# A two-layer-norm encoder trunk on eight cores: last down products regrouped by output tile, layer norms kept in PSUM, first output tile finished by ScalarE and GpSimd

## The edit

The down products of slices 18 to 21 come after the last up product. For these four, TensorE first makes row tile 0's part of all four slices, then row tile 1's first half of columns for all four, then its second half. Four hidden slices are held in place of three. Each half is signalled, and VectorE adds the residual and takes the statistics half by half. Sums, statistics and the centring of both norms read and write PSUM in place of SBUF. Row tile 0 is scaled by ScalarE and its shift added by GpSimd, in parts of 256 and 768 columns; row tile 1 stays with VectorE. Four stores replace three. The arithmetic is otherwise the same.

```diff
-HID = 3
+HID = 4
+KEEP = 4
@@ places
-    hid_hi = m.at(R_WXL + 20544, "hidden_hi", [HID, OWN], F32R)
-    hid_lo = m.at(R_WXL + 23616, "hidden_lo", [HID, OWN], F32R)
+    hid_hi = m.at(R_LRU + 2 * KD * Q * 4, "hidden_hi", [HID, OWN], F32R)
+    hid_lo = m.at(R_LRU + 2 * KD * Q * 4 + HID * OWN * 4, "hidden_lo", [HID, OWN], F32R)
...
+    FIRST_PARTS = [slice(0, 256), slice(256, D)]
@@ stores
+            for at, ready, n, t in ((FIRST_PARTS[0], y0_ready, 1, 0), (bass.ts(0, D // 2), y_ready, 1, 1),
+                                    (bass.ts(1, D // 2), y_ready, 2, 1), (FIRST_PARTS[1], y0_ready, 2, 0)):
+                sp.wait_ge(ready, n)
+                sp.dma_start(out[bass.ts(t, P), at], RES[t][:, at]).then_inc(out_stored, 16)
@@ GpSimd, end
+            def shift_first(part):
+                at = FIRST_PARTS[part]
+                pool.wait_ge(scaled, part + 1)
+                g.tensor_tensor(out=RES[0][:, at], in0=RES[0][:, at], in1=shift2[:, at], op=ALU.add
+                                ).then_inc(y0_ready, 1)
+
+            pool.wait_ge(var2, 1)
+            root_var(P, 0).then_inc(rstd2, 1)
+            shift_first(0)
+            pool.wait_ge(var2, 2)
+            root_var(P, 1).then_inc(rstd2, 1)
+            shift_first(1)
@@ ScalarE, end
+            act.wait_ge(rstd2, 1)
+            act.wait_ge(centred, 1)
+            for at in FIRST_PARTS:
+                nc.scalar.activation(RES[0][:, at], pair[2][:, at], ACT.Copy, scale=rstd[:, 0, :]).then_inc(scaled, 1)
@@ VectorE, first norm
-            def layer_norm(a, r, i, gain, shift, ready, n, done):
+            def layer_norm(a, sums, r, i, gain, shift, ready, n, done):
...
-                own.did(v.scalar_tensor_tensor(a, a, mean_var[0:r, i, 0:1], gain[0:r, :], ALU.subtract, ALU.mult))
+                own.did(v.scalar_tensor_tensor(sums, sums, mean_var[0:r, i, 0:1], gain[0:r, :], ALU.subtract,
+                                               ALU.mult))
...
-                v.scalar_tensor_tensor(a, a, rstd[0:r, i, :], shift[0:r, :], ALU.mult, ALU.add
+                v.scalar_tensor_tensor(a, sums, rstd[0:r, i, :], shift[0:r, :], ALU.mult, ALU.add
...
-                        v.tensor_tensor(out=res[:, at], in0=res[:, at], in1=pair[n][0:r, at], op=ALU.add
-                                        ).then_inc(summed, 1)
+                        own.did(v.tensor_tensor(out=sums[:, at], in0=sums[:, at], in1=res[:, at], op=ALU.add))
@@ VectorE, second norm
+            def add_down(i, half):
+                sums = pair[2 + i][:, half_of(half)]
+                dve.wait_ge(down_half, 2 * i + half + 1)
+                own.did(v.tensor_tensor(out=sums, in0=sums, in1=RES[i][:, half_of(half)], op=ALU.add))
                 own.wait()
+                own.did(v.bn_stats(stats[:, i, 6 * half:6 * half + 6], sums))
...
             def centre(i):
                 dve.wait_ge(var2, i + 1)
+                v.scalar_tensor_tensor(pair[2 + i][:, :], pair[2 + i][:, :], mean_var[:, i, 0:1], gain2[:, :],
+                                       ALU.subtract, ALU.mult).then_inc(centred, 1)
...
-            add_down(0)
-            mean_and_var(RES[0], P, 0, var2)
+            add_down(0, 0)
+            add_down(0, 1)
+            aggregate(0)
+            add_down(1, 0)
             centre(0)
-            add_down(1)
-            scale(0, 1)
-            mean_and_var(RES[1], P, 1, var2)
+            add_down(1, 1)
+            aggregate(1)
             centre(1)
-            scale(1, 2)
+            dve.wait_ge(centred, 2)
+            scale(1, half_of(0))
+            scale(1, half_of(1))
@@ TensorE, feed-forward part
-                if t >= HID - 1:
-                    down_product(t - HID + 1)
-            for t in range(NF - HID + 1, NF):
-                down_product(t)
+                if 2 <= t < NF - KEEP + 2:
+                    down_product(t - 2)
+
+            kept = range(NF - KEEP, NF)
+            for t in kept:
+                down_ready(t)
+                for half in range(2):
+                    last = down_half_product(t, 0, half)
+                    if t == NF - 1:
+                        last.then_inc(down_half, 1)
+            for half in range(2):
+                for t in kept:
+                    last = down_half_product(t, 1, half)
+                last.then_inc(down_half, 1)
```

More of the change, by code:

```diff
@@ L353, in program @@
     (pool_const, soft_act, rates_ready, proj_done, proj_hi, proj_lo, mask_done, q_halo_done, res_row, carried, y_lru_done,
-     valid_done, near_ready, near_split, xc_in, recip_done, down_tile) = map(sem, (
+     valid_done, near_ready, near_split, xc_in, recip_done, down_half, centred, scaled, y0_ready) = map(sem, (
         "pool_const", "soft_act", "rates_ready", "proj_done", "proj_hi", "proj_lo", "mask_done", "q_halo_done", "res_row",
-        "carried", "y_lru_done", "valid_done", "near_ready", "near_split", "xc_in", "recip_done", "down_tile"))
+        "carried", "y_lru_done", "valid_done", "near_ready", "near_split", "xc_in", "recip_done", "down_half", "centred", "scaled", "y0_ready"))
     (scored, max_done, exp_done, normed, probs_turned, split_hi, split_lo, halo_copied, attended, out_hi,
@@ L360, in program @@
         "attended", "out_hi", "out_lo", "y_lru_hi", "y_lru_lo"))
-    (mixed, half_mixed, summed, var1, rstd1, h1_ready, h1_turned, h1_hi, h1_lo, up_done, up_in, up_ready, conv1_done,
+    (mixed, half_mixed, var1, rstd1, h1_ready, h1_turned, h1_hi, h1_lo, up_done, up_in, up_ready, conv1_done,
      gelu_done, product_done, hid_hi_done, hid_lo_done, down_done, carried2, var2, rstd2, y_ready) = map(sem, (
-        "mixed", "half_mixed", "summed", "var1", "rstd1", "h1_ready", "h1_turned", "h1_hi", "h1_lo", "up_done",
+        "mixed", "half_mixed", "var1", "rstd1", "h1_ready", "h1_turned", "h1_hi", "h1_lo", "up_done",
         "up_in", "up_ready", "conv1_done", "gelu_done", "product_done", "hid_hi_done", "hid_lo_done",
@@ L553, in _ @@
                 load_job(j)
[L554 to L560, removed]
+            for at, ready, n, t in ((FIRST_PARTS[0], y0_ready, 1, 0), (bass.ts(0, D // 2), y_ready, 1, 1),
+                                    (bass.ts(1, D // 2), y_ready, 2, 1), (FIRST_PARTS[1], y0_ready, 2, 0)):
+                sp.wait_ge(ready, n)
+                sp.dma_start(out[bass.ts(t, P), at], RES[t][:, at]).then_inc(out_stored, 16)
+            sp.wait_ge(out_stored, 64)
         @block.gpsimd
@@ L765, in _ @@
                 cut_up(t)
-            for i in range(2):
-                pool.wait_ge(var2, i + 1)
-                root_var(P, i).then_inc(rstd2, 1)
+            def shift_first(part):
[9 more added lines that the diff above has]
+            shift_first(1)
         @block.scalar
@@ L1314, in _ @@
             for i, (r, _, n) in enumerate(ROWS1):
-                res = RES[i][0:r, :]
+                res, sums = RES[i][0:r, :], pair[n][0:r, :]
                 if i < 2:
                     dve.wait_ge(mixed, i + 1)
-                    v.tensor_tensor(out=res, in0=res, in1=pair[n][0:r, :], op=ALU.add).then_inc(summed, 1)
-                    dve.wait_ge(summed, i + 1)
-                    mean_and_var(res, r, i, var1)
+                    own.did(v.tensor_tensor(out=sums, in0=sums, in1=res, op=ALU.add))
+                    own.wait()
+                    mean_and_var(sums, r, i, var1)
                 else:
@@ L1327, in _ @@
                         dve.wait_ge(*ready)
-                        v.tensor_tensor(out=res[:, at], in0=res[:, at], in1=pair[n][0:r, at], op=ALU.add
-                                        ).then_inc(summed, 1)
-                        dve.wait_ge(summed, 3 + half)
-                        own.did(v.bn_stats(stats[0:r, i, 6 * half:6 * half + 6], res[:, at]))
+                        own.did(v.tensor_tensor(out=sums[:, at], in0=sums[:, at], in1=res[:, at], op=ALU.add))
+                        own.wait()
+                        own.did(v.bn_stats(stats[0:r, i, 6 * half:6 * half + 6], sums[:, at]))
                     own.wait()
@@ L1335, in _ @@
                     turn_low(0)
-                layer_norm(res, r, i, gain1, shift1, (var1, rstd1), i + 1, h1_ready)
+                layer_norm(res, sums, r, i, gain1, shift1, (var1, rstd1), i + 1, h1_ready)
             turn_low(2)
@@ L1376, in _, with aggregate, scale @@
             dve.wait_ge(carried2, 2)
-            def add_down(i):
-                dve.wait_ge(down_tile, i + 1)
-                own.did(v.tensor_tensor(out=RES[i], in0=RES[i], in1=pair[2 + i][:, :], op=ALU.add))
+            H = D // 2
+            half_of = lambda half: bass.ts(half, D // 2)
+            def add_down(i, half):
+                sums = pair[2 + i][:, half_of(half)]
+                dve.wait_ge(down_half, 2 * i + half + 1)
+                own.did(v.tensor_tensor(out=sums, in0=sums, in1=RES[i][:, half_of(half)], op=ALU.add))
                 own.wait()
+                own.did(v.bn_stats(stats[:, i, 6 * half:6 * half + 6], sums))
```

(43 more changed lines are left out.)

## What the kernel has to compute

```python
def layer_norm(x, g, b):
    mu = jnp.mean(x, axis=-1, keepdims=True)
    var = jnp.mean(jnp.square(x - mu), axis=-1, keepdims=True)
    return (x - mu) * lax.rsqrt(var + LN_EPS) * g + b

def conv_gated_ffn(h):                        # h: 2048 x 1024
    u = causal_dwconv(h @ w_up + b_up, fconv_w, fconv_b)      # w_up: 1024 x 5632
    val, gate = jnp.split(u, 2, axis=-1)
    return (gelu(gate) * val) @ w_down + b_down               # w_down: 2816 x 1024

h = layer_norm(x, ln_in_g, ln_in_b)
mix = hybrid_mixer(h)                         # attention, recurrent branch, out projection
h = layer_norm(ALPHA * h + mix, ln1_g, ln1_b)
ffn = conv_gated_ffn(h)
h = layer_norm(ALPHA * h + ffn, ln2_g, ln2_b)
```

## The kernel as it stood

| what | value |
|---|---|
| time, median of 2 runs | 587.33 us (586.71 to 587.94) |
| profiled execution, its own time | 588.64 us |
| its span, slowest core | 586.8 us (cores 580.9 to 586.8) |
| TensorE busy | 524.3 us (89%) |
| VectorE busy | 434.1 us (74%) |
| ScalarE busy | 319.5 us (54%) |
| GpSimd busy | 212.1 us (36%) |
| TensorE busy in 560 to 570 us | 10.00 of 10.00 us, granted clock 1.00 |
| TensorE busy in 570 to 580 us | 3.75 of 10.00 us, granted clock 0.91 |
| VectorE busy in 570 to 580 us | 7.37 of 10.00 us |

### One profiled run, no edit

One profiled execution on the slowest core, in us unless ns is written; L12 is line 12 of the kernel. 1 busy time (PEld: TensorE's weight loads), 2 busy tenths in 40 slices (PEclk: granted clock), 3 DMA queues, 4 the chain that ended last, 5 costly groups with the idle time before them and its releaser, 6 DMA issues.

```text
span 586.8 us, 8631 instructions; the slowest of 8 cores (580.9 to 586.8 us)
## 1 busy us (share of the span) xinstructions
PE 524.3 (89%) x3183; PEld 475.4 (81%) x3183; DVE 434.1 (74%) x688; ACT 319.5 (54%) x492; POOL 212.1 (36%) x312
## 2 busy tenths in 40 slices
PE   2666999896999999999899899699999999999991
PEld 1655987785879899888889888599999999999980
DVE  5976899988787779730586626669888788888837
ACT  3666988986475567310566631065656555554510
POOL 1432658868461700720465321102322133223202
PEclk9877999998999999999899989989999999999997
DMA  7913090000002435140021183165676665555301
GB/s 223 287 36 108 2 283 5 2 0 1 1 1 79 129 109 179 37 144 0 10 79 65 31 187 107 36 224 180 199 201 209 191 201 182 180 183 183 106 0 72
DMA packets 18512, 65.30 MB, mean 111 GB/s; under 512 B 2195, under 2 KB 2595, under 8 KB 18470
## 3 DMA queue, kind: packets, MB, share of 16 engines
q1 hardware_dynamic: 18470, 64.75, 36.0%
HBM read 63.69 MB, written 1.05 MB: 110 GB/s over the span
## 4 chain that ended last, share of the span: by engine, by line
PE 66%; DVE 13%; POOL 7%; ACT 5%; issue 5%; DMA 3%; SPq 0%; DVEq 0%; POOLq 0%; ACTq 0%
PE pair L194 15%; PE pair L195 15%; PE pair L196 15%; PE pair L1643 10%; PE pair L1596 5%; DMA z<-in_x 3%; DVE xc L1063 3%; PE pair L1539 2%; POOL state L636 2%; POOL xc_lo L627 2%; PE pair L1549 2%; DVE stats L1015 1%; DVE stats L1016 1%; POOL hT_lo L599 1%; DVE h_part L1050 1%
## 5 line engine op out<-in xcount | busy, mean ns | idle before, releaser
L194 PE MATMUL pair<-h1T_hi,ffn_hi 128*128 128x258 f32 x352 | 100.7, 286 | 0.5 <-DVE h1T_lo L1310 0.5
L778 ACT ACTIVATE ffn_hi<-raw 128x1024 fp32r<-128x1024 f32 x66 | 69.8, 1060 | 56.1 <-PE pair L1643 30.3
L195 PE MATMUL pair<-h1T_lo,ffn_hi 128*128 128x258 f32 x352 | 100.1, 284 | 0.0
L196 PE MATMUL pair<-h1T_hi,ffn_lo 128*128 128x258 f32 x352 | 100.0, 284 | 0.0
L761 POOL TENSOR_SCALAR up<-up,cols 128x2 f32<-128x2 f32 x44 | 46.4, 1056 | 139.3 <-ACT up L984 139.3
L1008 DVE TENSOR_TENSOR ffn_lo<-raw,ffn_hi 128x1024 fp32r<-128x1024 f32 x66 | 80.4, 1221 | 14.1 <-ACT ffn_hi L778 14.1
L194 PEld LDWEIGHTS pair<-h1T_hi,ffn_hi 128*128 128x128 f32 x352 | 67.3, 191 | 1.4 <-DVE h1T_lo L1310 0.6
L195 PEld LDWEIGHTS pair<-h1T_lo,ffn_hi 128*128 128x128 f32 x352 | 67.6, 192 | 0.9
L196 PEld LDWEIGHTS pair<-h1T_hi,ffn_lo 128*128 128x128 f32 x352 | 67.1, 191 | 0.0
L194 PE MATMUL pair<-hT_hi,wxl_hi 128*128 128x384 f32 (+2 forms) x160 | 58.1, 363 | 4.8 <-DVE hT_lo L1044 3.8
L195 PE MATMUL pair<-hT_lo,wxl_hi 128*128 128x384 f32 (+2 forms) x160 | 57.3, 358 | 0.0
(11 more groups left out here) (214 smaller groups left out, 1390.2 us busy)
## 6 DMA issues: line engine op xcount, KB each, us to landing
raw<-in_weights SPq DMA_DIRECT2D x95, 512.0 KB, 4.5
z<-in_x SPq DMA_DIRECT2D x16, 512.0 KB, 7.7
gain<-in_ln_g SPq DMA_DIRECT2D x2, 512.0 KB, 7.1
shift<-in_ln_b SPq DMA_DIRECT2D x2, 512.0 KB, 9.0
gain<-in_ln_in_g SPq DMA_DIRECT2D x1, 512.0 KB, 9.1
shift<-in_ln_in_b SPq DMA_DIRECT2D x1, 512.0 KB, 10.6
b_out<-in_b_out SPq DMA_DIRECT2D x1, 512.0 KB, 3.8
near_a<-in_near SPq DMA_DIRECT2D x1, 512.0 KB, 4.3
```

The costliest lines, as they stand in the source:

```text
L194: pe.matmul(out, w_hi, x_hi, start=start, stop=False)
L195: pe.matmul(out, w_hi, x_lo, start=False, stop=False)
L196: return pe.matmul(out, w_lo, x_hi, start=False, stop=stop)
L778: nc.scalar.activation(hi, raw[:, j % RAW_SLOTS, :], ACT.Copy, scale=weight_scale(j)).then_inc(w_hi_done, 1)
```

## Forecast, written ahead of the run

TensorE's work was taken to set the tail's start: last matmul 573.8, VectorE's end 578.4, GpSimd's 578.7, plus 2.7 us store, about 581.4. With 0.5 us first-norm gain and 0.3 us loss considered, it predicted 581.8 us, between 580.2 and 584.2.

## On the chip

Run time went down by 0.54%.

The changed kernel takes 583.95 us, median of 11 runs (582.32 to 586.01), for 587.18 us before (10 runs, 585.23 to 588.2). The ratio is 0.9946, 95% interval 0.993 to 0.9961: 2.3 to 4.1 us less. The forecast was 581.8 us in 580.2 to 584.2, a gain of 5.4 to 5.5 us, so the time lies in the range and the gain is 3.2 us.

A forecast was written before the change was run, and what follows sets the result against it.

The forecast's parts named there:

- the order of the last down products: Feed-forward end: tile 0 is summed and centred, and half of tile 1 summed, while TensorE works; tail before 13.0 us.
- The sum was 4.6 us: VectorE's work left behind the last matmul at 573.8, with hand-overs 4.6 us, so it ends near 578.4.
- GpSimd was to end last: Last norm: GpSimd begins tile 0's last 768 columns at about 576.5, takes 2.2 us and ends at 578.7, after VectorE.
- 1.1 us for 384 columns: GpSimd's assumed rate in the last norm, from which tile 0's last 768 columns were put at 2.2 us.
- GpSimd's first step of the reciprocal root: Last norm: 1.30 us beside a VectorE pass over SBUF, 0.23 beside one reading PSUM, so it hides behind the centring.
- The last stores: End of the kernel: the store adds 2.7 us, as before, behind GpSimd's end at 578.7, giving about 581.4.
- the hand-over to ScalarE and GpSimd: Last norm: VectorE keeps only two half scales (1.4 us); GpSimd handles tile 0's last 768 columns in 2.2 us.
- the forecast tail, 7.6 us: From the last matmul's end at about 573.8 to the span's forecast end at about 581.4; before, 13.0 us.
- 0.5 us from the first norm: First norm: the halo rows' root no longer waits behind VectorE, worth some 0.5 us.
- 0.3 us for stall and PSUM passes: Brief TensorE stall before the last hidden slice, plus PSUM passes giving back a few tenths: 0.3 us for both.
- the stall might drop the clock and cost 7 us: If the stall lowered the granted clock, the last 30 matmuls would take 7 us more, ending at about 589 us.
- TensorE's 572 us of work: Feed-forward part: TensorE has no gap, so its 572 us of work set when the tail can begin.

## Looking back

### Why the prediction was right, and by how much its size was off

**The main cause.** It was forecast that the order of the last down products would let the norm of tile 0 run behind TensorE. It did, and this is the largest part of why the kernel is faster (587.18 to 583.95 us): the tail, from the last matmul to the end of the span, fell from 13.0 to 8.2 us, and with the order alone put back it was 11.6 us. VectorE ended 10.4 us behind the last matmul before, 4.5 us after the change, and 7.9 us with the old order.

**What is left on VectorE.** The sum was 4.6 us (half an add, half the statistics, aggregate, centring, two half scales); measured 4.48 us, with every pass as long as in SBUF. GpSimd was to end last, 4.9 us behind TensorE; it ended at 4.43, since its 768 columns took 1.79 us and not 2.2. The forecast took 1.1 us for 384 columns from a row of another GpSimd operation, but that figure is a mean over widths of 256, 384 and 512 columns; those of 384 alone take 1.01 us.

**Reading from PSUM.** GpSimd's first step of the reciprocal root, one column wide, was to shrink from 1.30 to 0.23 us once VectorE's centring beside it read PSUM; it took 0.22. The second norm alone put back in SBUF lengthens the tail to 10.5 us, and the time was 585.5 us. That is more than the 0.8 us which the wait cost before, because GpSimd now also adds tile 0's shift there, and holds VectorE for 1.5 us. The parts are not additive: the order of the products and PSUM, each taken away alone, cost 3.4 and 2.3 us, together more than the 4.8 us gained.

**The stores: the step that failed.** The last stores were taken to end 2.7 us behind the last result, as before. They ended 3.7 us behind it. Before, tile 0's 512 KB were long stored when tile 1's halves came. Now 384 KB of tile 0 come at the same moment as tile 1's 512 KB, and 0.93 MB leave in one block at about 380 GB/s. Without the store of those 384 KB the tail was 7.1 us. With tile 0 scaled by VectorE in one pass, VectorE ended 1.1 us later and the stores took 2.6 us: tail 8.15 us, as changed. So the hand-over to ScalarE and GpSimd, forecast as part of the gain, brought none. That the forecast tail, 7.6 us, missed the measured 8.2 by only 0.6 is in part luck: the stores were 1.0 us too cheap, and GpSimd's end, taken as the last, was 0.4 us too late.

**TensorE's path: a term with the wrong sign.** 0.5 us from the first norm less 0.3 us for stall and PSUM passes was forecast as a gain of 0.2 us. Measured per core, the path from the mixer's last matmul to the last matmul of all grew by 0.3 us (196.81 to 197.13). TensorE's stall ahead of the last hidden slice was 0.4 us. The gap from the mixer's last matmul to the first up product shrank by the 0.5 us that were forecast (6.35 to 5.85), but the granted clock was at half there (0.50) and came back at a time of its own, so that an earlier start was half lost: the low clock covered 4.7 us of the up products on the mean of the cores after the change, 4.05 before, and half of that difference is 0.3 us. With the first norm alone put back into SBUF the path was only 0.25 to 0.3 us longer than changed, and not 0.5. Gap, stall and low clock add up to a loss of 0.2 us; the last 0.1 us stays open. That the stall might drop the clock and cost 7 us did not happen; the clock stood at 1.00 from its return behind the mixer to the last matmul on all eight cores. The forecast also spoke of TensorE's 572 us of work: 572.4 us is the time on the trace at which row tile 0's sum is complete, while TensorE is busy for 524.3 us in all; no term of the sum hangs on it.

**From 4.5 to 3.2 us.** Worked out within the cores, the change gives 4.5 us. Over 15 runs of the kernel before, taken in a later set, and 12 of the changed one, the mean core went from 583.25 to 579.06 us (4.2), and the slowest core, which sets the time, from 585.7 to 582.0 us (3.7). The two profiles shown differ by 5.0 us because the one before was of an execution at 588.64 us, above its median. The medians of time differ by 3.2 us (2.3 to 4.1); those 15 runs have a median of 587.69 us in place of 587.18, and against it the difference is 3.7 us. So about 0.5 us lies in which runs of the kernel before are taken. The rest, from 4.5 to 3.7 us, is not explained further: the cores of one execution come out of the mixer up to 6 us apart, and whether the change has any part in that spread was not tried.

### What to carry to other kernels

When a reduction over rows follows a chain of accumulating products, finish one row tile's products for several slices first, and let its norm run behind the next tile's; price what is left behind the last matmul pass by pass, and then the bytes that are stored at the very end, since work that is handed to idle engines gains nothing if its output leaves together with the rest. Keep sums in PSUM where a GpSimd step runs beside VectorE's passes. Time saved in a gap after which the clock is still low counted by half here (0.25 to 0.3 of 0.5 us). And look at how much work covers the wait for the last input: 18 matmuls, 4.2 us, covered the last hidden slice's 4.2 us with nothing to spare, and TensorE stalled for 0.4 us.

### What the runs showed that was not expected

- VectorE and GpSimd held each other up in either direction: beside a VectorE pass over two SBUF operands a one-column GpSimd step took 1.30 us for 0.22; where GpSimd's 1.79 us addition began first, VectorE's two half scales took 2.88 us for 1.41. With one operand in PSUM, the same addition and the same scales ran side by side at 1.79 and 1.41 us. Which step is held was not always the first: in the first norm of the kernel before, the halo rows' one-column step began 0.05 us behind VectorE's centring over SBUF and took 0.21 us all the same, and it was the GpSimd step after it that took 1.38 us for 0.56. In the last norm the one-column step, 0.06 us behind, was held. What decides between the two was not tested.
- The changed kernel's last stores ran at one rate, about 380 GB/s, whether they were 0.93 MB or, with one store left out, 0.53 MB; and 0.8 to 0.9 us more passed from the last byte to the end of the span, on the mean of the cores of both kernels.
- After the mixer the low clock came 3.1 to 4.6 us behind its last matmul, on cores of the same kernel too, and lasted 6.8 us on every core of every kernel, whether the up products began 5.85 or 6.35 us behind that matmul. It covered 3.6 to 5.7 us of the up products. An idle stretch therefore cost a core more or less from run to run with nothing changed.
